# A two-block transformer kernel: the first block's delta rule on partition halves, with its own memory and another order of weight units

**Profile.** One profiled execution on the slowest core, in us unless ns is written; L12 is line 12 of the kernel. 1 busy time (PEld: TensorE's weight loads), 2 busy tenths in 40 slices (PEclk: granted clock), 3 DMA queues, 4 the chain that ended last, 5 costly groups with the idle time before them and its releaser, 6 DMA issues.

```text
span 1579.1 us, 26482 instructions
## 1 busy us (share of the span) xinstructions
PE 1456.9 (92%) x10802; PEld 1361.7 (86%) x10802; DVE 951.8 (60%) x1491; ACT 774.1 (49%) x1392; POOL 474.2 (30%) x496
## 2 busy tenths in 40 slices
PE   0699999999898889999799998999989999899997
PEld 0688999898797879999687988999988798899997
DVE  2846696993963667776553336767665333676764
ACT  1366656622512465455554555646455445564643
POOL 0435446452544548432021110303021211030301
PEclk9999999998988989999888999999998989999999
DMA  9544466341300636554322224555452222455541
GB/s 389 167 161 148 134 225 217 119 147 41 120 28 32 227 110 218 174 187 148 107 93 68 94 87 144 179 174 176 150 161 81 81 81 94 145 176 174 174 151 37
DMA packets 62088, 221.85 MB, mean 140 GB/s; under 512 B 7536, under 2 KB 11664, under 8 KB 58768
## 3 DMA queue, kind: packets, MB, share of 16 engines
q1 hardware_dynamic: 61968, 220.16, 41.8%
HBM read 219.09 MB, written 1.05 MB: 139 GB/s over the span
## 4 chain that ended last, share of the span: by engine, by line
PE 81%; DVE 7%; ACT 4%; POOL 3%; DMA 3%; issue 1%; SPq 1%; DVEq 0%; ACTq 0%; POOLq 0%
PE bank L1173 79%; PE bank L1176 2%; DVE arena L1897 2%; DVE weights_lo L1889 2%; DMA w_ada_late<-in_w_late 1%; DVE arena L1889 1%; ACT arena L1510 1%; DMA raw_weights<-in_weights 1%; DVE arena L2030 1%; ACT weights_hi L1516 1%; POOL w_ada_late L2312 1%; SPq L1135 1%; DVE arena L1893 1%; POOL u_lo L2301 1%; POOL hin_lo L2301 0%
## 5 line engine op out<-in xcount | busy, mean ns | idle before, releaser
L1889 DVE TENSOR_TENSOR weights_lo<-raw_weights,weights_hi 128x1024 fp32r<-128x1024 f32 (+1 forms) x367 | 457.1, 1248 | 341.2 <-ACT weights_hi L1516 340.3
L1173 PE MATMUL bank<-hin_hi,weights_hi 128*128 128x272 f32 (+1 forms) x2104 | 629.2, 299 | 25.8 <-POOL hin_lo L2301 18.3
L1516 ACT CAST weights_hi<-raw_weights 128x1024 fp32r<-128x1024 f32 (+1 forms) x367 | 378.8, 1033 | 478.4 <-PE bank L1173 454.6
L1173 PE MATMUL bank<-hin_hi,weights_lo 128*128 128x272 f32 (+1 forms) x2104 | 610.6, 290 | 0.0
L1173 PE MATMUL bank<-hin_lo,weights_hi 128*128 128x272 f32 (+1 forms) x2104 | 610.1, 290 | 0.0
L1173 PEld LDWEIGHTS bank<-hin_hi,weights_hi 128*128 128x128 f32 x2104 | 408.5, 194 | 39.5 <-issue 34.8
L1173 PEld LDWEIGHTS bank<-hin_lo,weights_hi 128*128 128x128 f32 x2104 | 408.5, 194 | 3.4 <-issue 2.9
L1173 PEld LDWEIGHTS bank<-hin_hi,weights_lo 128*128 128x128 f32 x2104 | 408.3, 194 | 0.0
L1173 PE MATMUL bank<-u_hi,weights_hi 128*128 128x272 f32 (+1 forms) x784 | 234.4, 299 | 8.1 <-POOL u_lo L2301 7.5
L2312 POOL TENSOR_SCALAR w_ada_late<-w_ada_late,c_act 128x256 f32<-128x256 f32 x128 | 160.1, 1253 | 232.4 <-DMA w_ada_late<-in_w_late 232.4
L1173 PE MATMUL bank<-u_hi,weights_lo 128*128 128x272 f32 (+1 forms) x784 | 225.1, 287 | 0.0
(11 more groups left out here) (114 smaller groups left out, 1078.4 us busy)
## 6 DMA issues: line engine op xcount, KB each, us to landing
raw_weights<-in_weights SPq DMA_DIRECT2D x343, 512.0 KB, 3.4
w_ada_late<-in_w_late SPq DMA_DIRECT2D x16, 1024.0 KB, 6.5
raw_weights<-in_weights SPq DMA_DIRECT2D x24, 384.0 KB, 3.0
arena<-in_w_early SPq DMA_DIRECT2D x8, 1024.0 KB, 11.9
constants<-in_consts SPq DMA_DIRECT2D x1, 1240.0 KB, 8.3
residual<-in_x SPq DMA_DIRECT2D x1, 1024.0 KB, 13.8
arena<-in_rel_rev SPq DMA_DIRECT2D x1, 1024.0 KB, 9.4
out_x<-residual SPq DMA_DIRECT2D x8, 128.0 KB, 2.0
```

Of the source, the lines that this page charges most:

```text
L1173: return e.matmul(dst, left, right, start=start, stop=stop)
L1516: e.copy(unit_hi(i), unit_raw(i)).then_inc(S["split_hi"], 1)
L1889: return e.tensor_tensor(dst, a, b, op)
```

**Starting point.**

| what | value |
|---|---|
| median of 3 runs | 1582.41 us (1576.0 to 1585.49) |
| the profiled execution's own time | 1581.15 us |
| its span in the trace | 1579.1 us |
| TensorE matmul busy | 1456.9 us (92%), 10802 instructions |
| VectorE busy | 951.8 us (60%) |
| ScalarE busy | 774.1 us (49%) |
| GpSimd busy | 474.2 us (30%) |
| chain that ended last | TensorE 81%, VectorE 7%, ScalarE 4%, GpSimd 3%, DMA 3% |
| HBM read | 219.09 MB, 139 GB/s over the span |

**Reference program.**

```python
mod = (silu(c) @ w_ada + b_ada)                 # 6 x 1024: shift, scale, gate, twice
h = x * (1.0 + scale_t) + shift_t
qkv_a, z_a, beta_raw, a_raw, q_b, k_b, v_b, gates = split(h @ w_in)
# gated delta rule, chunks of 64, per head
a_low = where(strict, (k*beta) @ k.T * decay, 0)
sol = triangular_solve(a_low + eye, [v*beta, k*beta*exp(g)])   # u, w
qk = where(causal, q @ k.T * decay, 0)
for n in range(4):                                             # the recurrence
    v_new = u_n - w_n @ state
    o_n = (q_n * exp(g_n)) @ state + qk_n @ v_new
    state = state * exp(g_last) + (k_n * exp(g_last - g_n)).T @ v_new
o_a = o * rsqrt(mean(o*o) + eps) * norm_w * silu(z_a)
# band: each chunk attends to its own and up to eight earlier chunks, a bias by distance
o_b = softmax(q_b @ k_b.T * dh**-0.5 + rel_bias[dist]) @ v_b
gate_a, gate_b = sigmoid(gates + b_gate)
mix = (gate_a * (o_a @ w_branch_a) + gate_b * (o_b @ w_branch_b)) @ w_o
x = layernorm(alpha * x + gate_t * mix)          # then a gated FFN with a width-3 convolution
```

**Modification.** The delta groups get memory of their own beside the band's, which keeps three pairs of heads and two pairs of biases in rings. Their 64x64 blocks lie stacked on the partition halves, even chunks above odd ones, and each product is done by eight 64-wide matmuls where it was four 128-wide ones. The bias is laid out ahead as Toeplitz rows and loaded as it is added, with no flip on TensorE. The gates go through tanh (sigmoid(x) = (1 + tanh(x/2))/2, the half folded into the modulation's gate). The units come in another order, and the ring of loaded weights has six places instead of eight.

```diff
-NRAW, NUNIT, NATT, NDBUF, NFOX, NOUT = 8, 4, 4, 9, 5, 3
+NRAW, NUNIT, NPAIR, NBIAS, NATT, NFOX, NOUT = 6, 4, 3, 2, 4, 5, 3
...
-POOL x_lo_even 0.93 late_sum 3.4 merged_lo 0.93 dg_qe 1.6 dg_o_gate 1.3 ffn_mul 0.78 u_lo 0.93 no_gate 0.76 fox_scale 1.95
+POOL x_lo_even 0.93 late_sum 1.7 merged_lo 0.93 oa_lo 0.93 dg_o_gate 1.3 ffn_mul 0.78 u_lo 0.93 no_gate 0.76 fox_scale 1.95
...
     o.weights(("w_thin", None), 0, D, 0, P, h, SEQ, evac_rows, "rows")
-    o.weights(W, 0, D, q_b, q_b + D, h, SEQ, keep("qb"), "qb")
-    o.weights(W, 0, D, q_b + D, q_b + 2 * D, h, SEQ, keep("kb"), "kb")
-    o.weights(W, 0, D, q_b + 2 * D, q_b + 3 * D, h, SEQ, evac_vb, "vb")
-    o.weights(W, 0, D, qkv_a, qkv_a + 3 * D, h, SEQ, evac_conv_a, "qkv_a")
-    o.weights(W, 0, D, z_a, z_a + D, h, SEQ, keep("z"), "z")
-    o.weights(W, 0, D, gates + D, gates + 2 * D, h, SEQ, evac_gate(8), "gate_b")
+    for g in range(A_HEADS // 2):
+        for a in range(3):
+            c = qkv_a + (8 * a + 2 * g) * P
+            o.weights(W, 0, D, c, c + 2 * P, h, SEQ, lambda n, i, first=8 * a + 2 * g: evac_conv_a(first + n, i), "qkv_a")
+    o.weights(W, 0, D, z_a, z_a + D, h, SEQ, evac_z, "z")
+    for j in range(B_HEADS // 2):
+        for a, evac in enumerate((keep("qb"), keep("kb"), evac_vb)):
+            c = q_b + a * D + j * P
+            o.weights(W, 0, D, c, c + P, h, SEQ, lambda n, i, j=j, evac=evac: evac(j, i), "vb")
+    o.weights(W, 0, D, gates + D, gates + 2 * D, h, SEQ, evac_gate_b, "gate_b")
+    o.weights(W, 0, D, gates, gates + D, h, SEQ, evac_gate_a, "gate_a")
     o.weights(("w_branch_b", None), 0, D, 0, D, lambda k: ("ob_lo", k), SEQ, evac_branch_b, "branch_b")
-    o.weights(W, 0, D, gates, gates + D, h, SEQ, evac_gate(0), "gate_a")
-    o.weights(("w_branch_a", None), 0, D, 0, D, u_operand("oa"), SEQ, evac_branch_a, "branch_a")
+    o.weights(("w_branch_a", None), 0, D, 0, D, lambda k: ("oa_lo", k), SEQ, evac_branch_a, "branch_a")
...
     def delta_group(g):
-        yield from need(("table_exp", 1), *[("ob_lo", k) for k in range(KD)])
+        yield from need(("table_exp", 1))
         if g >= 2:
-            yield from need(("u_lo", "oa", 2 * g - 4), ("u_lo", "oa", 2 * g - 3))
+            yield from need(("dg_o_gain", g - 2))
...
-        NFA = 19712
+        NFA = 22400
...
-            def four(b, left, right):
-                for i in range(4):
-                    t = mm(b[:, i * P:(i + 1) * P], left(i), right(i))
-                return t
+            def each_block(b, at_, left, right):
+                for i in range(4):
+                    for r in range(2):
+                        t = mm(b[half(r), at_ + i * CH:at_ + (i + 1) * CH], left(i, r), right(i, r))
+                return t
...
-            def dg_xlt(g, l):
-                b = enter("dg_xlt", g, l)
...
-                four(b, lambda i: dg(g, XX)[:, i, :], lambda i: dg(g, WT)[:, i, :]).then_inc(S["dg_xlt"], 1)
             def dg_xl(g, l):
                 b = enter("dg_xl", g, l)
-                four(b, lambda i: dg(g, WT)[:, i, :], lambda i: dg(g, XX)[:, i, :]).then_inc(S["dg_xl"], 1)
+                pe.wait_ge("dg_wt", at("dg_wt", g, l))
+                if l < 5:
+                    each_block(b, 0, lambda i, r: WT(g)[half(r), i, :], lambda i, r: XX(g)[half(r), i, :])
+                each_block(b, 4 * CH, lambda i, r: XX(g)[half(r), i, :], lambda i, r: WT(g)[half(r), i, :]).then_inc(S["dg_xl"], 1)
...
-            def bias_flip(i):
-                b = enter("flip", i)
...
-                mm(b[:, :], C("flip"), bias_b[:, 2 * i:2 * i + 2, :]).then_inc(S["bias_flip"], 1)
...
-            def gate_recip(n):
-                g, r = gate_tile(n), at("gate_recip", n)
-                dve.wait_ge("gate_exp", at("gate_exp", n))
-                ts(g, g, 1.0, ALU.add).then_inc(S["gate"], 1)
-                dve.wait_ge("gate", 2 * r - 1)
-                e.reciprocal(g, g).then_inc(S["gate"], 1)
...
+            def gate_tanh(b):
+                x = gate_b if b else gate_a
+                act.wait_ge("gate_raw", max(at("gate_raw", 8 * b + n) for n in range(8)))
+                fn(x, x, ACT.Tanh, scale=0.5).then_inc(S["gate_tanh"], 1)
...
             def branch_a(n, i):
+                x = gate_a[:, n, :]
                 dve.wait_ge("unit", unit_done(i))
+                dve.wait_ge("gate_tanh", at("gate_tanh", 0))
+                stt(x, x, 1.0, unit_out(i), ALU.add, ALU.mult).then_inc(S["merged"], 1)
                 dve.wait_ge("merged", 2 * at("branch_a", n) - 1)
+                dve.wait_ge("merged_b", at("weigh_b", n // 2))
+                tt(x, x, yb[:, n, :], ALU.add).then_inc(S["merged"], 1)
```

More of the change, by code:

```diff
@@ L52 @@
     NPRM += _n
-_CST = [("ident", P), ("flip", P), ("ones", LEN2), ("mask_low", P), ("mask_up", P), ("levels", 6 * P), ("halves", P),
+_CST = [("ident", P), ("ident2", CH), ("ones", LEN2), ("mask_low", CH), ("mask_up", CH), ("levels", 6 * CH), ("halves", P),
         ("fox_mask", LEN2), ("restart_gla", LEN2), ("restart", SEQ)]
@@ L339, in evac @@
         def evac(n, i):
-            if name == "z":
-                yield from need(*[("band_scores", h) for h in range(B_HEADS)])
+            if n >= NPAIR:
+                yield from need(("band_scores", 2 * (n - NPAIR)), ("band_scores", 2 * (n - NPAIR) + 1))
             r = yield from do(f"keep_{name}", n, tile=i)
@@ L344, in keep, with evac_z @@
         return evac
+    def evac_z(n, i):
+        yield from need(("table_silu", 0))
+        r = yield from do("z_silu", n, tile=i)
+        give(("unit", i), "z_silu", r)
     def evac_vb(n, i):
@@ L352, in evac_vb @@
         yield from do("vb_turn", n)
+        if n >= NPAIR:
+            yield from need(("band_out", 2 * (n - NPAIR)), ("band_out", 2 * (n - NPAIR) + 1))
         r = yield from do("vb_keep", n)
@@ L359, in evac_conv_a, with evac_gate_b, evac_gate_a @@
         give(("unit", i), "conv_a_taps", 3 * r)
[L361 to L372, removed]
+    def evac_gate_b(n, i):
+        r = yield from do("gate_raw", 8 + n, tile=i)
+        give(("unit", i), "gate_raw", r)
+    def evac_gate_a(n, i):
+        yield from need(("dg_kwd", n // 2), ("dg_kk", n // 2))
+        r = yield from do("gate_raw", n, tile=i)
+        give(("unit", i), "gate_raw", r)
     def evac_branch_b(n, i):
-        yield from need(("gate_recip", 8 + n))
-        r = yield from do("branch_b", n, tile=i)
-        give(("unit", i), "merged_b", r)
+        yield from need(("dg_vt", n // 2))
+        r = yield from do("keep_yb", n, tile=i)
+        give(("unit", i), "yb_kept", r)
     def evac_branch_a(n, i):
-        yield from need(("gate_recip", n), ("branch_b", n))
+        yield from need(("gate_tanh", 0), ("weigh_b", n // 2))
         r = yield from do("branch_a", n, tile=i)
@@ L399, in evac_mix @@
     def evac_mix(n, i):
-        yield from need(("mod", 4 + n // 2))
+        yield from need(("half_gate",))
         r = yield from do("mix", n, tile=i)
@@ L577, in late, with alpha_x, biases @@
             give(("ada", 4 + j), "mod", r)
-    def bias():
+    def alpha_x():
         yield from need(*[h(k) for k in range(KD)])
         yield from do("x_alpha")
[L582 to L589, removed]
+    def biases():
+        yield 40.0
+        for j in range(B_HEADS // 2):
+            if j >= NBIAS:
+                yield from need(("band_max", 2 * (j - NBIAS)), ("band_max", 2 * (j - NBIAS) + 1))
+            put("bias_load", j)
+            o.ended[("bias", j)] = o.now + 3.0
+            o.at(o.now + 3.0, None)
     def delta_rows():
@@ L599, in band_head @@
     def band_head(h):
-        yield from need(("keep_qb", h // 2), ("keep_kb", h // 2), ("bias_keep", h // 2))
+        yield from need(("table_exp", 1), ("keep_qb", h // 2), ("keep_kb", h // 2), ("bias", h // 2))
         if h >= NATT:
@@ L625, in silus, with gates_open, half_gate @@
     def silus():
-        yield from need(("delta_cols",), *[("band_scale", h) for h in range(B_HEADS)])
+        yield from need(("delta_cols",))
         yield from do("table_silu", 0)
[L628 to L632, removed]
-        yield from do("table_exp", 1)
+        for g in range(A_HEADS // 2):
+            for a in range(3):
+                yield from need(*[("conv_a_taps", 8 * a + 2 * g + n) for n in range(2)])
+                yield from do("qa_silu", a, g)
+        yield from need(*[("z_silu", n) for n in range(8)])
+        yield from do("table_exp", 1)
+    def gates_open():
+        yield from need(*[("dg_o_rsqrt", g) for g in range(A_HEADS // 2)], *[("band_scale", h) for h in range(B_HEADS)],
+                        *[("gate_raw", n) for n in range(16)])
+        yield from do("table_silu", "gates")
+        put("gate_tanh", 1)
+        put("gate_tanh", 0)
+        for a in range(4):
+            yield from need(("gate_tanh", 1), ("keep_yb", 2 * a), ("keep_yb", 2 * a + 1))
+            put("weigh_b", a)
+    def half_gate():
+        yield from need(*[("mod", j) for j in range(4, 8)])
+        put("half_gate")
```

(135 more changed lines are left out.)

437 lines of the change are left out of this document (216 added, 221 removed).

**Predicted.** TensorE, with holes, was taken to limit block 1. Gains of 25 us (holes), 25 us (clock) and 7 us (flips), some 57 us, less 22 us for late modulation, left 35 us net: 1547 us, range 1505 to 1592 us.

**Outcome.** The edit cost 2.1% of the run time.

The changed kernel takes 1614.8 us (four runs, 1610.8 to 1618.8) against 1581.9 us: 1.021 of the time before (95% interval 1.018 to 1.025), 33 us slower. Its span in the trace is 1614.2 us.

What follows compares the result with a forecast made beforehand.

Steps and rivals of the forecast that it cites:

- Late columns: Block 1: TensorE, in order, waits for late modulation's columns; 1 to 2 us lost per round, 22 us over 16 rounds.
- a round of late modulation: One 6.4 us transfer, then eight scalings of 1.25 us and seven sums of 0.89 us on GpSimd: some 23 us.
- Its rival: Late modulation: every round loses 5 us, 80 us in all, about 1605 us; slower by over 0.5% had chance 0.19.
- Clock: Block 1's slow stretches: weight matmuls fill the delta chain's waits, giving full clock and 116 ns spacing, about 25 us.
- three slow stretches: Block 1: 420 to 440 us at clock 0.74, 480 to 500 us at 0.69, and the last recurrence, 13.9 us.
- 64-wide products: Splitting products into 64-wide halves doubles their count at half the columns; counted as no change on TensorE.
- The gross gain: Block 1, before the late modulation's loss: holes, slow stretches and flips together worth some 57 us.
- filled holes: Block 1: delta groups start after the first 33 units, their waits filled with weight matmuls, worth about 25 us.
- the flips: Eight 512-wide flips dropped from TensorE, worth some 7 us.

**Why the prediction was wrong.**

The forecast was 1547 us, between 1505 and 1592, and faster at 0.72. It came out 33 us slower, at 1614.8 us.

**The main cause.** Two costs in block 1 together outweigh a real gain. With the assumed duration of one late scaling and sum put back from 1.7 to 3.4 us the kernel took 1561.7 us, 53 us less; with the recurrence's first product taken over 128 rows as well it took 1531.7 us, 30 us less again. (That product is the first of the two that each step of the recurrence sums to v_new; the change put it on the 64 rows of its chunk.) Taken over 128 rows with the 1.7 us left in place it gave 33 us by itself, so the two costs add up. The kernel without both costs, whose v_new also holds the other chunk's part, is 46 us faster than the kernel before that ran beside it. So the rebuilding brings about 46 us and the two costs take about 83.

**Late columns: the right mechanism, sized far too small.** The prediction put a round of late modulation at 23 us, the pace at which the new order asks for one at 19 us, and took 1 to 2 us lost per round, 22 us in all. The round was right: 22.9 us on average in the 13 rounds that do not stretch over a recurrence. The loss was not. The typical scaling and sum, 0.93 and 0.73 us at the median, do fit in 1.7 us; what the table did not hold was a transfer of 5.1 us assumed as 3.0, and scalings that take longer now and then (means of 1.17 and 0.86 us). TensorE waited 32.8 us in 12 waits directly, 2.7 us each, and most of its short stretches at half clock lie beside such waits; with the pace put back, 53 us came back. The forecast did not follow its own numbers: 23 less 19 is 4 us a round and 64 us over 16 rounds, by which the gain of 57 us would have been used up. Its rival, 5 us lost per round and 1605 us, lay nearer to that than the 1 to 2 us. The kernel before with only this duration set to 1.7 us shows it alone: 1618.5 us, 41 us slower.

**Clock: the sign was wrong.** The prediction counted on 25 us from full clock in three slow stretches (two of which are largely the same time: the recurrence that starts at 477.4 us lies mostly within 480 to 500). It expected weight matmuls to fill the waits. But the first recurrence held 36 of them in 46 us, where the first one of before held 24 in 27 us: no denser than it had been. Each of the two recurrences took 46 us for some 170 matmuls in all, where the first one of before took 27 us for 156, and the time at half clock (1.2 GHz, a granted clock of 0.50) in the first 620 us rose from 55 to 150 us, most of it in two stretches of 44 us in these recurrences. There the first part of the rebuilt step alternates between products on 64 and on 128 rows, where the kernel before had 128 throughout, and before each change of shape the weight load stands idle: 0.36 us per product at full clock and 0.61 us at half, against 0.21 us at full clock where the shape stays. With the assumed duration back at 3.4 us, the first product on 128 rows took the time at half clock from 92 to 38 us and the whole time down by 30 us. That the change of shape matters by itself is borne out with the products as they are: in a version with the first products, which do not need the state, taken ahead of the recurrence, swapping the second head's two output products in each step took 15 us from the time (11 us by the ratios to before) and 27 us from the half clock. That rows matter as well is suggested by one shape on 64 rows, which gained 8 us only, within the noise, against the 30 us of one shape on 128. Why the clock falls, and how these two combine in it, stays open: a version with more weight matmuls between the products had only 34 us at half clock and still took 1552.2 us.

**64-wide products: counted as nothing, worth some 26 us.** The prediction took eight 64-wide products in place of four full ones as no change on TensorE. The matmuls of one shape in a stretch full of solve products (costliest groups, shapes apart; line, engine, shape, count, busy us), before and after:

```profile
L1173 PE MATMUL bank<-arena 128*128 128x128 f32 x144 | 17.1, 276 | 0.0
```

```profile
L1206 PE MATMUL bank<-arena 64*64 64x64 f32 x432 | 15.4, 221 | 0.0
```

17.1 us for 144 instructions is 119 ns each, 15.4 us for 432 is 36 ns. A product is two instructions, and two 64-wide ones replace one: 142 ns for 238. The kernel before has 544 such instructions in block 1, that is 68 wide products for each of the four groups; 96 ns less for each make an estimate of 26 us. The Trainium skill, page "TensorEngine Tiling (Array Packing)", section Overview, lists 64x64 as four independent tiles; 36 ns against 119, well under half at half the columns, agrees with tiles that overlap.

**The gross gain: right in its sum, in part by luck.** Without the two costs the units of block 1 end at 488 us, 60 us before the old 547, and the gross forecast was 57: 25 for filled holes, 25 for the clock, 7 for the flips. But some 26 of the 60 us are the 64-wide products that it counted as nothing, and the clock gave less: the time at half clock before the end of the units fell from 41 to 17 us, worth an estimate of 12 us at double speed. Some 22 us are left for the holes, the flips and the rest, against 32 forecast; no run takes these apart. Of the 60 us, 10 are given back later in the profiled runs (the spans differ by 50 us): with the assumed duration at 3.4 us the last late columns come too late for the shorter block, a single wait of 7.8 us at about 600 us.

**What to carry to other kernels.**

When a plan fixes the order of an in-order engine, an assumed duration is a promise: take a round from issue to issue out of the trace, transfer included, and if the sum of a prediction says four lost per round, do not write one or two. Packing small products into halves of the array pays where many of one shape follow each other (36 against 119 ns an instruction), and costs where halves and full products alternate in a serial chain. Group such products by shape, or take out of the chain what does not need the state; here both, with a pace that fits the round, turned 2% slower into 3% faster.

**What was not expected of the hardware.**

TensorE stayed at half clock for 44 us on end although the record shows it busy throughout (260 to 280 us: busy 20.0 of 20 us, clock 0.50), and twice, each time in the recurrence. A swap of two products within a step, same operands and same sums, cut the time at half clock from 58 to 31 us in the profiled runs.
